# Moving the own-pair distances of a gated recurrence from GpSimd to VectorE

## The chip, the cores and the metric

The kernel runs on the eight cores of one Trainium2 chip, as one launch with no exchange between the cores. The metric is the device time of the slowest core in microseconds (us), median of several runs.

## The reference, cut to what matters

One layer of a bidirectional hybrid encoder on 512 tokens of width 2048. A normalised input is projected into many column groups. Eight of its heads are a gated linear recurrence, run forwards and backwards, whose decays come from a forget gate:

```python
f = lb + (1.0 - lb) * jax.nn.sigmoid(z)
logf = jnp.log(jnp.maximum(f, F_MIN))
k = (1.0 - lb) * jax.nn.sigmoid(-z)
...
b = jnp.cumsum(gb, axis=-2)
diff = b[:, :, :, None, :] - b[:, :, None, :, :]
decay = jnp.exp(jnp.where(tri[:, :, None], diff, NEG))
att = jnp.einsum('bhtk,bhsk,bhtsk->bhts', qb, kb, decay)
```

The other eight heads are a neighbourhood attention with a softmax. Both branches are projected back, merged by gates, projected once more, and a last gated term is added. The change concerns only the differences `diff` between cumulated logarithms of tokens that belong to the same core.

## The kernel before, in words

Each core owns 64 tokens (OWN) and computes everything that these need. The weights stream from HBM in 340 units of 512 KB (the list PLAN, built by unit_plan, lines 89 to 131). A unit is "own" (a projection of the 64 own tokens, four matmul groups of about 0.9 us in all), "z" or "key" (gate or key columns of one head for all tokens, 24 matmuls), "x" or "val" (values, after the heads). For each unit ScalarE copies the raw weights into a rounded high part (split_hi, line 524), VectorE subtracts it to get the low part (split_lo, line 757), and TensorE multiplies with both. There are six buffers for high parts, so ScalarE can be at most six units ahead of TensorE; twelve raw buffers let the loads on the SyncE queue run ahead.

The order of work is written out by hand. On every engine a loop runs over the units, and the table AT says behind which unit's split each step of each head h stands. Within one unit the steps of VectorE come in the order in which they stand in its loop. For the recurrence of head h the steps are, in their order:

- VectorE scale_z, ScalarE sigmoids, VectorE forget_floor, ScalarE logs;
- VectorE cumulate (lines 851 to 854): four scans, which write cum_w (own tokens), cum_m and cum_o (other tokens) and raise cum_ready;
- ScalarE far_decays (lines 583 to 585), behind cum_ready; VectorE far_sides (lines 883 to 886);
- GpSimd distances (line 484): six subtractions of 128x128 elements, one for each level 32, 16, 8, 4, 2, 1 of a halving of the 64 own tokens; each takes from every cumulated value in a block the value at the middle of that block, and writes lev_k. They wait for cum_ready, and for inner_done of the head before, and the last one raises dist_ready;
- ScalarE inner_decays (lines 589 and 591), behind dist_ready: absolute value and exponential over lev_k;
- VectorE level_sides (lines 874 and 878): products of lev_k with queries and keys;
- TensorE inner (line 1256) and far (lines 1276 and 1279), then VectorE sum_pairs (lines 891 and 895), TensorE fold_pairs (line 1263), VectorE place_hgrn.

For heads 2 to 6 cumulate stands at unit O1+9, where O1 is the last gate unit of that head, far_sides at O1+10, inner_decays and level_sides at O1+11. For head 0 cumulate stands at unit 12, inner_decays at 21, inner at 33; for head 1 cumulate at 47, far_decays, far_sides, inner_decays, level_sides and inner all at 52. For head 7 cumulate stands at 168, inner_decays and level_sides at 169, inner at 171.

GpSimd's own queue holds, for each head: the store of a merge gate (heads 5 to 7), distances, then the load of the attention's bias for that head (load_bias, line 472), which waits until the bias before has been used.

Of the kernel before, what the change touches and what calls it, by code (L numbers as in the profile page):

```python
# [31 lines left out]
ALU = mybir.AluOpType  # L32
# [6 lines left out]
P = 128  # L39
# [3 lines left out]
OWN = S // CORES  # L43
# [10 lines left out]
LEVELS = (32, 16, 8, 4, 2, 1)  # L54
# [82 lines left out]
O1 = [POS["z", h, 1, 1] for h in range(H)]  # L137
# [8 lines left out]
def after(units, places, **others):  # L146

    return [n + others.get(f"h{h}", places) for h, n in enumerate(units)]


AT = dict(
    scale_zm=after(Z1, 10, h0=3, h1=7, h7=2), scale_zo=after(O1, 4, h0=3), group_sigmoid=after(O1, 7, h0=1, h1=1, h7=6), sigmoids=after(O1, 6, h0=5, h1=5, h7=7), silu=after(O1, 8, h0=9, h1=1, h7=6), floor=after(O1, 6, h0=5, h1=5),
    own_keys=after(O1, 7, h0=6, h1=6, h7=6), logs=after(O1, 9, h0=8, h1=7, h7=8), cumulate=after(O1, 9, h0=8, h1=8, h7=8), far_decays=after(O1, 9, h0=12, h1=13, h7=11), inner_decays=after(O1, 11, h0=17, h1=13, h7=9),
    far_sides=after(O1, 10, h0=LAST[G_HQ] + 9 - O1[0], h1=13, h7=11), level_sides=after(PAIR, -1), inner=after(PAIR, -1, h0=0, h7=1), sum_pairs=after(PAIR, 0, h0=3, h1=2, h7=5),
    fold=after(PAIR, 0, h0=5, h1=2, h7=2), place=after(PAIR, 6, h0=9, h1=5),
    scale_keys=after(K1, 4, h0=3, h1=5, h7=3), square_keys=after(K1, 5, h0=9, h1=7), key_sums=after(ATT, 3, h0=2, h1=4, h7=0), score=after(ATT, 4, h0=2), key_norms=after(ATT, 5, h1=9, h7=9),
    scores=after(ATT, 8, h0=5, h1=9, h6=10, h7=9), soft_exp=after(ATT, 10, h0=11, h1=11, h6=12), soft_norm=after(ATT, 10, h0=11, h1=9, h6=12),
    turn_prob=after(ATT, 10, h1=12, h7=14), place_soft=after(ATT, 17, h0=14, h1=14, h7=20),
)
# [70 lines left out]
def build_program():  # L230
    nc = bass.Bass("TRN2", target_bir_lowering=False)
# [18 lines left out]
    with ExitStack() as ctx:  # L250
        def sb(name, shape, dt=F32, where=ctx):
            return where.enter_context(nc.sbuf_tensor(name, shape, dt))

        def sem(name):
            return ctx.enter_context(nc.semaphore(name))
# [66 lines left out]
        with ExitStack() as heads:  # L322
# [7 lines left out]
            cum_w = sb("cum_w", [P, 2 * (OWN + 2)], F32, heads)  # L330
# [4 lines left out]
            lev_k = sb("lev_k", [P, 2, NLEV, OWN], F32, heads)  # L335
# [32 lines left out]
        s = {n: sem(n) for n in names}  # L368
# [4 lines left out]
        TT, TS, STT = nc.vector.tensor_tensor, nc.vector.tensor_scalar, nc.vector.scalar_tensor_tensor  # L373
# [45 lines left out]
        def cum_own():  # L419
            return cum_w.rearrange("p (d t) -> p d t", d=2)[:, :, 0:OWN]  # L420
# [41 lines left out]

        @block.gpsimd
        def _(pool):
            GT = nc.gpsimd.tensor_tensor
            for dst, src in ((ident, identity), (pairs, pair_mask), (pen, penalty)):
                pool.dma_start(dst[:, :], src).then_inc(s["const_in"], 16)
            pool.dma_start(p_in[:, :, :], p_feat).then_inc(s["const_in"], 16)
            def load_bias(h):
                if h:  # L470
                    pool.wait_ge(s["s_biased"], h)
                pool.dma_start(b_in[:, :], bias[h]).then_inc(s["bias_in"], 16)

            def distances(h):

                pool.wait_ge(s["cum_ready"], h + 1)
                if h:
                    pool.wait_ge(s["inner_done"], h)
                rows = cum_w[:, 0:2 * (OWN + 1)].rearrange("p (d t) -> p d t", d=2)
                for l, half in enumerate(LEVELS):  # L480
                    n = OWN // (2 * half)
                    v, o = (v.rearrange("p d (b w) -> p d b w", w=2 * half) for v in (cum_own(), lev_k[:, :, l, :]))
                    ref = rows[:, :, half:half + (n - 1) * 2 * half + 1:2 * half].rearrange("p d (b a) -> p d b a", a=1)
                    last = GT(o, v, ref.to_broadcast([P, 2, n, 2 * half]), ALU.subtract)  # L484
                last.then_inc(s["dist_ready"], 1)

            def store_merge(n):
                pool.wait_ge(s["gate_sig"], G_MA + n)
                pool.dma_start(merge_dram[n], g_tmp[:, :]).then_inc(s["merge_stored"], 16)

            pool.wait_ge(s["const_in"], CONSTS)
            pool.wait_ge(s["rstd_ready"], 1)
            load_bias(0)
            for h in range(H):
                if G_MA < h <= G_MB + 1:
                    store_merge(h - 1 - G_MA)
                distances(h)
                if h:
                    load_bias(h)

            store_merge(3)
            pool.wait_ge(s["p_placed"], H)
            pool.wait_ge(s["placed"], H)
            pool.wait_ge(s["att_lo"], 3)
            pool.wait_ge(s["merge_stored"], 16 * 4)
            for b in range(2):
                pool.dma_start(merge[b * OWN:(b + 1) * OWN], merge_dram[2 * b:2 * b + 2].rearrange("n t c -> t n c")).then_inc(s["merge_in"], 16)
            pool.dma_start(x2[:, :], x_own).then_inc(s["xown_in"], 16)
            for n in range(4):
                pool.wait_ge(s["g_out"], n + 1)  # L510
                pool.dma_start(out[:, halves(n)], x2[:, halves(n)]).then_inc(s["out_stored"], 16)
            pool.wait_ge(s["out_stored"], 64)
# [241 lines left out]
        def _(dve):  # L754
# [85 lines left out]
            def cumulate(h):  # L840

                dve.wait_ge(s["logs_ready"], h + 1)
                if h:
                    dve.wait_ge(s["far_exp"], h)
                    dve.wait_ge(s["dist_ready"], h)
                else:
                    dve.wait_ge(s["cum_zero"], 1)
                    dve.wait_ge(s["ones_set"], 2)
                scan = nc.vector.tensor_tensor_scan
                own = cum_own()  # L850
                scan(own[:, 0][:, ::-1], zeros[:, :], sig[:, OTHERS:S][:, ::-1], 0.0, ALU.add, ALU.add)
                scan(own[:, 1], zeros[:, :], sig[:, S + NOTH:], 0.0, ALU.add, ALU.add)
                scan(cum_m[:, 1:], pen[:, 0:OTHERS], sig[:, 0:OTHERS], 0.0, ALU.add, ALU.add)
                scan(cum_o[:, 0:NOTH][:, ::-1], pen[:, OTHERS:OTHERS + NOTH][:, ::-1], sig[:, S:S + NOTH][:, ::-1],  # L854
                     cum_o[:, NOTH:NOTH + 1], ALU.add, ALU.add).then_inc(s["cum_ready"], 1)

            def own_keys(h):
                dve.wait_ge(s["sigs_ready"], h + 1)
                if h:
                    dve.wait_ge(s["levk_ready"], h)  # L860
                    dve.wait_ge(s["inner_done"], h)
                for d, o in enumerate((slice(OTHERS, S), slice(S + NOTH, S + OT0))):
                    last = TS(own_k[:, d, :], neg[:, o], dir_col(OML, h, d), None, ALU.mult)
                last.then_inc(s["ownk_ready"], 1)
# [165 lines left out]
            for u in range(STARTED, N_UNITS):  # L1030
# [36 lines left out]
                for h in range(H):  # L1067

                    if u == AT["scale_keys"][h]:
                        scale_keys(h)  # L1070
                    if u == AT["scores"][h]:
                        scores(h)
                    if u == AT["soft_norm"][h]:
                        soft_norm(h)
                    if u == AT["place_soft"][h]:
                        place_soft(h)

                    if u == AT["scale_zm"][h]:
                        scale_z(h, 0)
                    if u == AT["scale_zo"][h]:  # L1080
                        scale_z(h, 1)
                    if u == AT["silu"][h] and h - 1 in (G_HG, G_NG):
                        silu(h - 1)
                    if u == AT["floor"][h]:
                        forget_floor(h)
                    if u == AT["own_keys"][h]:
                        own_keys(h)
                    if u == AT["cumulate"][h]:
                        cumulate(h)
                    if u == AT["far_sides"][h]:  # L1090
                        far_sides(h)
                    if u == AT["level_sides"][h]:
                        level_sides(h)
                    if u == AT["sum_pairs"][h]:
                        sum_pairs(h)
                    if u == AT["place"][h] and h < H - 1:
                        place_hgrn(h)
# [413 lines left out]
```

## Time and profile before

| what | value |
|---|---|
| runs of the kernel | 690.42, 690.7, 699.9 us; median 690.7 us |
| the profiled execution's own time | 691.22 us |
| its span on the slowest core (core 6) | 689.3 us |
| spans of the eight cores | 683.3 to 689.3 us |
| mean granted TensorE clock of the cores | 0.970 to 0.978 of full speed |
| busy: TensorE / VectorE / ScalarE / GpSimd | 634.2 / 557.1 / 469.4 / 48.4 us |

All windows and rows are of core 6. Times are microseconds from the start of its span. The time of a run is about 1.9 us longer than the span of the slowest core.

### The profile page before, as it was taken

How to read it: one execution, taken by the hardware profiler on the slowest of the kernel's cores; microseconds unless marked ns; L12 is line 12 of the kernel's file. 1: busy time of each engine (PE TensorE's matmuls, PEld its weight loads, DVE VectorE, ACT ScalarE, POOL GpSimd, SP SyncE). 2: the span in 40 equal slices, each digit the busy share in tenths (PEclk: the TensorE clock that was granted, in tenths of full speed). 3: DMA queues.
4: the chain of work that ended last, by engine and by line, in shares of the span. 5: the costliest groups of instructions: out<-in, count | busy, mean ns of one | idle time of the engine just before them, and what ended most of it. 6: DMA issues, size and time to landing. Idle time of an engine off the chain costs nothing.

```text
span 689.3 us, 10761 instructions; the slowest of 8 cores (683.3 to 689.3 us)
## 1 busy us (share of the span) xinstructions
PE 634.2 (92%) x3181; PEld 484.6 (70%) x3181; DVE 557.1 (81%) x686; ACT 469.4 (68%) x595; POOL 48.4 (7%) x75
## 2 busy tenths in 40 slices
PE   2999799799999999999999998899878999997993
PEld 1777578688787887887878875788778845554451
DVE  2969699887988979969878766878889997988745
ACT  3978867768677677777776673756767866747552
POOL 1005100501001010010010200000000000000001
PEclk9999999889999999999999999999979999999998
DMA  8987899747686786775975513999999999999961
GB/s 234 340 267 253 266 301 338 247 130 258 196 279 234 241 277 240 256 277 175 306 283 198 195 49 110 321 325 236 355 311 312 340 331 322 345 314 344 343 246 30
DMA packets 52824, 179.68 MB, mean 261 GB/s; under 512 B 6096, under 2 KB 6096, under 8 KB 52704
## 3 DMA queue, kind: packets, MB, share of 16 engines
q1 hardware_dynamic: 51296, 174.11, 76.8%
q0 software_dynamic: 1472, 4.88, 2.8%
q8 instruction: 27, 0.44, 0.3%
q14 instruction: 29, 0.24, 0.1%
HBM read 177.40 MB, written 1.57 MB: 260 GB/s over the span
## 4 chain that ended last, share of the span: by engine, by line
PE 76%; DVE 7%; issue 5%; ACT 5%; POOL 3%; DMA 3%; SPq 0%; ACTq 0%; DVEq 0%; POOLq 0%
PE ps L1166 13%; PE ps L1167 11%; PE ps L1182 10%; PE ps L1183 10%; PE ps L1184 10%; PE ps L1173 6%; PE ps L1214 3%; POOL lev_k L484 3%; ACT w_hl L524 3%; PE ps L1201 2%; PE ps L1202 2%; PE ps L1203 2%; DVE w_hl L757 2%; DMA x_in<-x_feat 2%; DVE mix_hl L962 1%
## 5 line engine op out<-in xcount | busy, mean ns | idle before, releaser
L757 DVE TENSOR_TENSOR w_hl<-w_raw,w_hl 128x1024 fp32r<-128x1024 f32 (+1 forms) x258 | 298.1, 1184 | 34.0 <-ACT w_hl L524 33.3
L524 ACT ACTIVATE w_hl<-w_raw 128x1024 fp32r<-128x1024 f32 (+1 forms) x258 | 254.0, 1023 | 52.3 <-PE ps L1184 29.9
L1182 PE MATMUL ps<-h_hl,w_hl 128*128 128x512 f32 (+1 forms) x384 | 141.3, 368 | 14.2 <-DVE w_hl L757 10.7
L1183 PE MATMUL ps<-h_hl,w_hl 128*128 128x512 f32 (+1 forms) x384 | 138.5, 361 | 0.0
L1184 PE MATMUL ps<-h_hl,w_hl 128*128 128x512 f32 (+1 forms) x384 | 138.4, 360 | 0.0
L1166 PE MATMUL ps<-w_hl,h_hl 128*128 128x512 f32 x256 | 104.8, 409 | 5.0 <-DVE w_hl L757 4.9
L1167 PE MATMUL ps<-w_hl,h_hl 128*128 128x512 f32 x256 | 102.3, 400 | 0.0
L1182 PEld LDWEIGHTS ps<-h_hl,w_hl 128*128 128x128 f32 x384 | 74.3, 194 | 29.6 <-issue 18.8
L1183 PEld LDWEIGHTS ps<-h_hl,w_hl 128*128 128x128 f32 x384 | 74.3, 193 | 11.4 <-issue 1.0
L1184 PEld LDWEIGHTS ps<-h_hl,w_hl 128*128 128x128 f32 x384 | 74.2, 193 | 10.7
L1166 PEld LDWEIGHTS ps<-w_hl,h_hl 128*128 128x128 f32 x256 | 49.2, 192 | 17.7 <-issue 7.0
L1167 PEld LDWEIGHTS ps<-w_hl,h_hl 128*128 128x128 f32 x256 | 49.4, 193 | 9.4
L757 DVE TENSOR_TENSOR spare_low<-spare,w_hl 128x1024 fp32r<-128x1024 f32 (+1 forms) x49 | 50.4, 1039 | 3.6 <-ACT w_hl L524 3.5
L524 ACT ACTIVATE w_hl<-spare 128x1024 fp32r<-128x1024 f32 (+1 forms) x49 | 44.0, 910 | 6.8 <-PE ps L1173 3.9
L1214 PE MATMUL ps<-w_hl,mix_hl 128*128 128x256 f32 x256 | 38.2, 294 | 11.3 <-DVE mix_hl L962 11.3
L484 POOL TENSOR_TENSOR lev_k<-cum_w 128x128 f32<-128x128 f32 x48 | 35.6, 770 | 157.3 <-DVE cum_o L854 157.3
L1214 PEld LDWEIGHTS ps<-w_hl,mix_hl 128*128 128x128 f32 x256 | 35.0, 198 | 14.1 <-issue 13.0
L627 ACT ACTIVATE mix_hl<-ps,vec 128x512 fp32r<-128x512 f32 x32 | 22.0, 686 | 26.6 <-PE ps L1203 26.4
L540 ACT ACTIVATE tmp_both<-ps 64x512 f32<-64x512 f32 x20 | 10.8, 588 | 36.3 <-PE ps L1167 34.6
L962 DVE SCALAR_TENSOR_TENSOR mix_hl<-ps,vec,mix_hl 128x512 fp32r<-128x512 f32 x32 | 23.9, 746 | 10.3 <-ACT mix_hl L627 10.2
L1201 PE MATMUL ps<-att_h_hl,w_hl 128*128 128x512 f32 x64 | 26.0, 406 | 0.0
L1202 PE MATMUL ps<-att_h_hl,w_hl 128*128 128x512 f32 x64 | 25.7, 401 | 0.0
(217 smaller groups left out, 881.6 us busy)
## 6 DMA issues: line engine op xcount, KB each, us to landing
w_raw<-weights SPq DMA_DIRECT2D x255, 512.0 KB, 7.3
spare<-weights SPq DMA_DIRECT2D x49, 512.0 KB, 17.4
x_in<-x_feat SPq DMA_DIRECT2D x7, 512.0 KB, 14.3
w_raw<-x_tok SPq DMA_DIRECT2D x12, 256.0 KB, 8.5
spare<-x_col SPq DMA_DIRECT2D x12, 256.0 KB, 10.6
early<-weights SPq DMA_DIRECT2D x4, 512.0 KB, 11.5
both<-bias POOLq DMA_DIRECT2D x8, 128.0 KB, 3.3
merge_dram<-tmp_both POOLq DMA_DIRECT2D x4, 256.0 KB, 5.8
```

The costliest lines, as they stand in the source:

```text
L484: last = GT(o, v, ref.to_broadcast([P, 2, n, 2 * half]), ALU.subtract)
L524: A(high(u), raw(u), ACT.Copy).then_inc(s["hi_done"], 1)
L757: TT(low(u), raw(u), high(u).bitcast(F32), ALU.subtract).then_inc(s["lo_done"], 1)
L1166: MM(o, side, hi(u, halves(c)), start=first, stop=False)
L1167: mm = MM(o, side, lo(u, halves(c)), start=False, stop=last)
L1173: mm = MM(ps[0:OWN, BANKS[g][c], :], side, raw(u)[:, halves(c)], start=False, stop=last)
L1182: MM(out_ps, hi(u, c), h_hl[:, kk, 0, tok], start=kk == 0, stop=False)
L1183: MM(out_ps, hi(u, c), h_low_tiles(kk)[:, tok.start // OWN:, :], start=False, stop=False)
L1184: mm = MM(out_ps, lo(u, c), h_hl[:, kk, 0, tok], start=False, stop=kk == KT - 1)
L1201: MM(o, hi(u, c), high, start=t == 0, stop=False, skip_group_check=True)
L1202: MM(o, hi(u, c), low, start=False, stop=False, skip_group_check=True)
L1214: mm = MM(o, mix_hl[:, k % 2, h], w_hl[:, first:second + 1:second - first, c], start=k == 0 and h % 2 == 0, stop=k == KT - 1 and h % 2 == ...
```

## The change

The function distances leaves GpSimd's program and stands, with the same six subtractions, the same two waits and the same semaphore at its end, in VectorE's program. It is called behind one unit's split after the scans: AT gets a row for it, which puts it at unit 13 for head 0, 48 for head 1, O1+10 (64, 86, 108, 130, 152) for heads 2 to 6 and 169 for head 7. In VectorE's loop it stands behind cumulate and ahead of far_sides. GpSimd keeps its DMAs.

```diff
 AT = dict(
...
+    distances=after(O1, 10, h0=9, h1=9, h7=9),
...
         @block.gpsimd
         def _(pool):
-            GT = nc.gpsimd.tensor_tensor
...
-            def distances(h):
-
-                pool.wait_ge(s["cum_ready"], h + 1)
-                if h:
-                    pool.wait_ge(s["inner_done"], h)
-                rows = cum_w[:, 0:2 * (OWN + 1)].rearrange("p (d t) -> p d t", d=2)
-                for l, half in enumerate(LEVELS):
-                    n = OWN // (2 * half)
-                    v, o = (v.rearrange("p d (b w) -> p d b w", w=2 * half) for v in (cum_own(), lev_k[:, :, l, :]))
-                    ref = rows[:, :, half:half + (n - 1) * 2 * half + 1:2 * half].rearrange("p d (b a) -> p d b a", a=1)
-                    last = GT(o, v, ref.to_broadcast([P, 2, n, 2 * half]), ALU.subtract)
-                last.then_inc(s["dist_ready"], 1)
...
                     store_merge(h - 1 - G_MA)
-                distances(h)
                 if h:
                     load_bias(h)
...
+            def distances(h):
+
+                dve.wait_ge(s["cum_ready"], h + 1)
+                if h:
+                    dve.wait_ge(s["inner_done"], h)
...
+                    last = TT(o, v, ref.to_broadcast([P, 2, n, 2 * half]), ALU.subtract)
+                last.then_inc(s["dist_ready"], 1)
...
                         cumulate(h)
+                    if u == AT["distances"][h]:
+                        distances(h)
                     if u == AT["far_sides"][h]:
                         far_sides(h)
```

## Rows read from the trace of the kernel before

**Rows 1.** The page's 40 slices, 17.2 us each: TensorE's busy tenths

```profile
PE   2999799799999999999999998899878999997993
```

**Rows 2.** The chain that ended last: start us, us, what; its GpSimd pieces

```profile
59.24 12.13 POOL lev_k L484 x6
...
121.30 9.49 POOL lev_k L484 x6
```

**Rows 3.** TensorE: its two long gaps (timeline), and one long window's busy times

```profile
75.65 0.47 PE L1166 MATMUL ps<-w_hl,h_hl 128*128 128x512 f32 x1 [4.32 <-DVE w_hl L757]
...
135.24 1.55 PE L1256 MATMUL ps<-lev_q,lev_k 128*64 128x64 f32 x24 [3.82 <-DVE lev_k L878]
...
150.00:390.00 240.00, 240.00 (x1308) 196.25 (x1307) 200.58 (x253) 174.47 (x208) 15.32 (x38) 1.00 0.73 245
```

**Rows 4.** Timelines in head 0: GpSimd's first subtraction, VectorE, ScalarE

```profile
59.24 10.31 POOL L484 TENSOR_TENSOR lev_k<-cum_w 128x128 f32<-128x128 f32 x1 [13.74 <-DVE cum_o L854]
...
59.02 10.27 DVE L757 TENSOR_TENSOR w_hl<-w_raw,w_hl 128x1024 fp32r<-128x1024 f32 x9
74.28 3.50 DVE L757 TENSOR_TENSOR w_hl<-w_raw,w_hl 128x1024 fp32r<-128x1024 f32 x3 [4.99 <-ACT w_hl L524]
...
71.45 0.84 ACT L589 ACTIVATE lev_k<-lev_k 128x768 f32<-128x768 f32 x1 [4.27 <-POOL lev_k L484]
```

**Rows 5.** Timelines in head 1: GpSimd's second subtraction, VectorE, ScalarE

```profile
122.44 6.24 POOL L484 TENSOR_TENSOR lev_k<-cum_w 128x128 f32<-128x128 f32 x1
...
130.04 0.48 DVE L886 TENSOR_TENSOR far_q<-far_q,q_t 128x128 f32<-128x128 f32 x1
...
130.87 0.85 ACT L589 ACTIVATE lev_k<-lev_k 128x768 f32<-128x768 f32 x1 [4.03 <-POOL lev_k L484]
```

**Rows 6.** Windows: busy PE, PEld, DVE, ACT, POOL; then clock, DMA share, GB/s

```profile
76.00:80.00 4.00, 4.00 (x12) 3.09 (x11) 3.59 (x5) 3.60 (x6) 0.00 (x0) 0.57 0.99 286
84.00:88.00 4.00, 4.00 (x24) 3.09 (x23) 4.00 (x5) 3.90 (x5) 0.00 (x0) 1.00 0.42 118
136.00:140.00 4.00, 4.00 (x33) 3.60 (x30) 3.66 (x6) 2.94 (x3) 0.55 (x1) 0.50 0.02 4
140.00:144.00 4.00, 4.00 (x13) 3.27 (x12) 3.80 (x5) 1.72 (x2) 0.00 (x0) 0.50 0.44 122
```

**Rows 7.** TensorE's timeline after a shorter gap, and the matmul that follows

```profile
520.63 1.18 PE L1214 MATMUL ps<-w_hl,mix_hl 128*128 128x256 f32 x8 [1.16 <-DVE mix_hl L962]
521.65 0.28 PE L1201 MATMUL ps<-att_n_hl,w_hl 128*128 128x256 f32 x1
```

**Rows 8.** VectorE's timeline: a product of the added operation's size, and its successor

```profile
164.60 0.28 DVE L886 TENSOR_TENSOR far_q<-far_q,q_t 128x128 f32<-128x128 f32 x1
164.81 1.21 DVE L757 TENSOR_TENSOR w_hl<-w_raw,w_hl 128x1024 fp32r<-128x1024 f32 x1
```

**Rows 9.** What VectorE waited for, 59.0 to 168.6: us in total, times, longest

```profile
DVE w_hl L757 <- ACT w_hl L524: 7.8, 3, 5.0
DVE lev_q L874 <- ACT lev_k L591: 2.4, 1, 2.4
DVE sig L837 <- ACT sig L572: 1.3, 2, 0.7
DVE cum_w L851 <- ACT sig L577: 1.0, 1, 1.0
```

**Rows 10.** Timelines, heads 2 and 3: VectorE's steps, TensorE's matmuls on their result

```profile
167.59 0.96 DVE L878 TENSOR_TENSOR lev_k<-lev_k,own_k 128x768 f32<-128x768 f32 x1
...
170.40 0.92 PE L1256 MATMUL ps<-lev_q,lev_k 128*64 128x64 f32 x24
...
211.56 0.67 DVE L883 SCALAR_TENSOR_TENSOR far_m<-neg,lbw,far_m 128x448 f32<-128x448 f32 x1
...
215.47 0.96 DVE L878 TENSOR_TENSOR lev_k<-lev_k,own_k 128x768 f32<-128x768 f32 x1
...
217.95 0.80 PE L1256 MATMUL ps<-lev_q,lev_k 128*64 128x64 f32 x21
```

More of the change, by code:

```diff
@@ L152 @@
     scale_zm=after(Z1, 10, h0=3, h1=7, h7=2), scale_zo=after(O1, 4, h0=3), group_sigmoid=after(O1, 7, h0=1, h1=1, h7=6), sigmoids=after(O1, 6, h0=5, h1=5, h7=7), silu=after(O1, 8, h0=9, h1=1, h7=6), floor=after(O1, 6, h0=5, h1=5),
-    own_keys=after(O1, 7, h0=6, h1=6, h7=6), logs=after(O1, 9, h0=8, h1=7, h7=8), cumulate=after(O1, 9, h0=8, h1=8, h7=8), far_decays=after(O1, 9, h0=12, h1=13, h7=11), inner_decays=after(O1, 11, h0=17, h1=13, h7=9),
+    own_keys=after(O1, 7, h0=6, h1=6, h7=6), logs=after(O1, 9, h0=8, h1=7, h7=8), cumulate=after(O1, 9, h0=8, h1=8, h7=8), distances=after(O1, 10, h0=9, h1=9, h7=9), far_decays=after(O1, 9, h0=12, h1=13, h7=11), inner_decays=after(O1, 11, h0=17, h1=13, h7=9),
     far_sides=after(O1, 10, h0=LAST[G_HQ] + 9 - O1[0], h1=13, h7=11), level_sides=after(PAIR, -1), inner=after(PAIR, -1, h0=0, h7=1), sum_pairs=after(PAIR, 0, h0=3, h1=2, h7=5),
@@ L855, in cumulate @@
                      cum_o[:, NOTH:NOTH + 1], ALU.add, ALU.add).then_inc(s["cum_ready"], 1)
+            def distances(h):
+                dve.wait_ge(s["cum_ready"], h + 1)
+                if h:
+                    dve.wait_ge(s["inner_done"], h)
+                rows = cum_w[:, 0:2 * (OWN + 1)].rearrange("p (d t) -> p d t", d=2)
+                for l, half in enumerate(LEVELS):
+                    n = OWN // (2 * half)
+                    v, o = (v.rearrange("p d (b w) -> p d b w", w=2 * half) for v in (cum_own(), lev_k[:, :, l, :]))
+                    ref = rows[:, :, half:half + (n - 1) * 2 * half + 1:2 * half].rearrange("p d (b a) -> p d b a", a=1)
+                    last = TT(o, v, ref.to_broadcast([P, 2, n, 2 * half]), ALU.subtract)
+                last.then_inc(s["dist_ready"], 1)
             def own_keys(h):
```

## The prediction

> **What bounds the kernel now.** I read the page's slices first: TensorE is busy nine tenths or more almost everywhere in the first 380 us, except in the 5th and the 8th slice, which have 7 [rows 1]. Then the chain that ended last: GpSimd does 7% of the busy share and yet stands in the chain with its six subtractions of head 0 (12.13 us) and of head 1 (9.49 us), in just those slices, and for no other head [rows 2]. Then TensorE's own gaps: 4.32 us ahead of 75.65, released by a split of VectorE, and 3.82 us ahead of 135.24, released by the level products. From 150 to 390 it has no gap at all [rows 3]. So for heads 2 to 6 TensorE is the bound, and only the two gaps can be won; head 7 comes last.
>
> Where do they come from? In head 0 the first subtraction takes 10.31 us, from 59.24 to 69.55; VectorE runs nine splits without a break from 59.02 to 69.29 [rows 4]. In head 1 the second takes 6.24 us and ends only as such a row of VectorE instructions ends [rows 5]. GpSimd is held up while VectorE is busy with two-input work; the subtraction itself takes about 0.4 us (12.13 less 10.31, over the other five). ScalarE then waits for GpSimd, 4.27 us to 71.45 and 4.03 us to 130.87 [rows 4, 5]; its next splits stand behind that wait, VectorE is idle 4.99 us for want of them [rows 4], or 2.4 us for the exponentials [rows 9], and TensorE behind VectorE.
>
> The gaps cost more than their length. After the first the granted clock is 0.57 from 76 to 80; after the second 0.50 from 136 to 144: half of full speed, 1.2 instead of 2.4 GHz [rows 6]. Lost: 0.43 x 4 = 1.7 us and 0.50 x 8 = 4.0 us. All in all 4.3 + 1.7 + 3.8 + 4.0 = 13.8 us of TensorE hang on these two waits. That is the ceiling.
>
> **The change, part by part.** Removed: 48 subtractions on GpSimd, and with them both long waits. GpSimd's bias loads and gate stores no longer stand behind distances; they wait for semaphores that other engines raise later, so nothing there gets earlier that matters, or later. Cost nothing.
>
> Added: six subtractions of 128x128 on VectorE for each head. The nearest row is the product of the same size: 0.28 us, but its successor starts 0.21 us after it [rows 8]. Six in a row: 6 x 0.21 = 1.26 us a head. Bounds: the lower end is that 0.21, since no row of this width passes faster; the upper is GpSimd's own 0.40, in case blocks as narrow as two elements hurt: 2.4 us a head. I take 1.26.
>
> The Trainium skill speaks against so many small tiles: VectorE: DVE Perf Modes, The TRN2 errata, says that an operation on SBUF pays a fixed price per instruction, and its tensor_tensor formula, (N+151)/0.96, gives an estimate of 0.29 us for 128 elements. The row's duration agrees (0.28), but its successor does not wait it out. By the formula the six would take 1.74 us, and the gain below would be 1.4 us less over three heads.
>
> The added waits: cum_ready is raised by VectorE's own scans, one split earlier; inner_done of the head before was raised long ago. Behind the six stand, on VectorE, far_sides, the next splits and level_sides; on ScalarE inner_decays, then the next splits.
>
> Head 0. VectorE's nine splits move by 1.26 to end at 70.55. ScalarE was free at 71.45 - 4.27 = 67.18 and takes the two exponential steps at once (1.7 us); its next split then is ready at about 69.9. So VectorE goes on at 70.55 instead of 74.28: 4.99 - 1.26 = 3.7 us won. TensorE, which ran dry at 71.33, waits some 0.5 us in place of 4.32, too short to lose its clock if rows 7 hold (1.16 us idle, and the next matmul takes the usual 0.28).
>
> Head 1. The distances stand at unit 48, so four splits come 1.26 us later, and TensorE, which follows about 0.4 us behind VectorE here, waits about 0.9 us for one of them. ScalarE goes on at 130.87 - 4.03 = 126.84 and has the decays at 128.5. VectorE's far_sides ended at 130.52; with 1.26 more, and without GpSimd beside it (0.48 against 0.28 for the same product [rows 5, 8], and as much again in the two before it), at about 131.2. There the 2.4 us idle [rows 9] end. Level products ready at 133.2 instead of 135.1: VectorE wins 1.9, and TensorE's 3.82 us become about 0.9 + 1.1, each no longer than the gap that cost no clock [rows 7]. I count the 4.0 us of slow clock as won, too.
>
> Head 2. TensorE could now be early by 3.7 + 1.9 + 4.0 = 9.6 us or a little more. But VectorE is early by only 3.7 + 1.9 = 5.6, and pays 1.26 once more: 4.3. It gets back the short waits in this stretch that came from ScalarE holding back for TensorE: of the 7.8 us behind splits 5.0 are counted and one of 2.2 stays (ScalarE's far_decays stand ahead of that split), which leaves 0.6; with some 1.5 of the 1.3 + 1.0 behind the gates, about 2 us [rows 9]. So its products are ready about 6.4 us early. Before, they lay ready at 168.55 and TensorE took them at 170.40 [rows 10]: 1.9 us of slack are used up. 6.4 + 1.9 = 8.3 us: VectorE, not TensorE, sets the gain, with a gap of one to one and a half us ahead of these matmuls.
>
> Heads 3 to 6. With the six ahead of far_sides (211.56), far_sides (1.13), one split (1.13) and two products (2.0) behind them, the level products end at 211.56 + 1.26 + 1.13 + 1.13 + 2.0 + 0.1 = 217.2, against 217.95 where TensorE takes them [rows 10]. Slack 0.8 us: no gap. The cover is gone from 2.0 us for the six on. Head 7: VectorE waits for keys there first, decays come 0.9 us later, and TensorE takes them over 9 us after they are ready; nothing. Everything after the heads starts from TensorE's progress and shifts as a whole.
>
> Sum, against the profiled execution: 691.2 - 8.3 = 682.9. That execution is 0.5 us over the median of the runs shown, 690.7; on their scale 682.4. Rounded to the side of a dearer instruction: 682.7.
>
> **The rivals.** (1) The clock falls all the same. Head 1 keeps two waits of about 1 us within some 6 us and head 2 another; no row shows the clock after two so near each other. If it falls for as long as in rows 6, 2 to 4 us go, and with six at up to 2.4 us (three heads x 1.1 = 3.4) the gain shrinks to 2 to 5 us: 686 to 689.
>
> (2) The loads take it back. The DMA share is 0.99 from 76 to 80, and TensorE's earlier units need weights earlier; against it stands the share of 0.42 from 84 to 88 [rows 6], a hole that came from the stall and would be filled. If the loads were full, head 0's part would be lost: about 4 us left, 687.
>
> (3) VectorE becomes the bound of every head. Place: the level products of heads 3 to 6. It decides from 2.0 us for the six on, that is 0.34 us each; at 0.6 us each they take 3.6, TensorE waits 1.6 us in each of heads 3 to 6 and loses as much in clock each time, 4 x 3.2 = 12.8 us, while the gain shrinks to 8.3 - 3 x 2.3 = 1.4: about 702, slower than before. For it: VectorE is busy 200.6 of these 240 us already [rows 3]. Against it: the price of rows 8.
>
> (4) More than counted: VectorE's other short waits go as well and TensorE keeps its full clock; then up to the ceiling of 13.8 less the 1.26 x 2 that VectorE must do: 11 us, 680.
>
> (5) The change does nothing: if the long subtractions were GpSimd's own slowness and the decays waited for something else anyway. Both waits name GpSimd [rows 4, 5], so hardly.
>
> **How the numbers follow.** Forecast 0.55; rival (1) 0.2; (2) 0.05; (3) 0.04; (4) 0.13; (5) 0.03. The range 679 to 688 holds the forecast, (4), (2) and most of (1). A measurement of this kernel tells about 2% (13.8 us) from no change, which happens to be the ceiling: faster by more 0.06, slower by more 0.02, within 0.92.
>
> **What would show it.** In the changed profile: no long wait of ScalarE ahead of line 589 in heads 0 and 1; VectorE's gap of 5 us near 70 gone; TensorE's two gaps down to about 0.5 and 2 x 1 us, the clock at 1.0 near 75 and 135; subtractions that start 0.21 us apart; a gap of one to one and a half us in head 2 ahead of the level matmuls; none in heads 3 to 6. Wrong if those heads show gaps, if the subtractions lie over 0.34 us apart, or if the clock falls.

## The result and the profile after

The changed kernel takes 684.68 us (median of four runs, 683.62 to 685.50). Its ratio to the kernel before is 0.9914, 95% interval 0.9889 to 0.9939: 5.9 us faster, between 4.2 and 7.7, which is less than 2%. Forecast were 682.7 us, from a gain of 8.3. In some executions the cores of a die run at a lower clock and end late; all times here leave those out, and since every run of the kernel before in the second series was of that kind, the four kernels of that series are compared with one another.

The page of the changed kernel first: its span, the busy times, then TensorE's busy tenths and its granted clock in 40 slices. The slowest core is now core 3, not core 6.

```profile
span 683.2 us, 10761 instructions; the slowest of 8 cores (675.1 to 683.2 us)
...
PE 630.6 (92%) x3181; PEld 480.0 (70%) x3181; DVE 564.5 (83%) x734; ACT 470.6 (69%) x595; POOL 12.7 (2%) x27
...
PE   2999999999999999999999987999788999997993
...
PEclk9999999999999999999999999999979999999998
```

The two sevens of [rows 1] are gone. The 48 instructions have changed engines, and GpSimd is almost empty.

Where the six subtractions stand now: VectorE's timeline of core 3 in heads 0, 1 and 2, with what runs behind them (in this kernel the splits are line 742 on VectorE and 509 on ScalarE).

```profile
59.47 1.19 DVE L742 TENSOR_TENSOR w_hl<-w_raw,w_hl 128x1024 fp32r<-128x1024 f32 x1
60.59 1.28 DVE L852 TENSOR_TENSOR lev_k<-cum_w 128x128 f32<-128x128 f32 x6
61.80 4.62 DVE L742 TENSOR_TENSOR w_hl<-w_raw,w_hl 128x1024 fp32r<-128x1024 f32 x4
...
119.72 1.29 DVE L852 TENSOR_TENSOR lev_k<-cum_w 128x128 f32<-128x128 f32 x6
120.93 3.48 DVE L742 TENSOR_TENSOR w_hl<-w_raw,w_hl 128x1024 fp32r<-128x1024 f32 x3
...
151.84 0.59 DVE L839 TENSOR_TENSOR_SCAN cum_o<-pen,cum_o,sig 128x192 f32<-128x192 f32 x1
154.67 1.23 DVE L742 TENSOR_TENSOR w_hl<-w_raw,w_hl 128x1024 fp32r<-128x1024 f32 x1 [2.23 <-ACT w_hl L509]
155.81 1.30 DVE L852 TENSOR_TENSOR lev_k<-cum_w 128x128 f32<-128x128 f32 x6
157.02 0.68 DVE L881 SCALAR_TENSOR_TENSOR far_m<-neg,lbw,far_m 128x448 f32<-128x448 f32 x1
```

Each six takes 1.21 us from its start to the next instruction's (61.80 - 60.59, and the same twice more): 0.20 us apiece. In head 2 they begin at 155.81, although the scans were over at 152.43 (151.84 and 0.59): a split stands ahead of them, and VectorE waits 2.23 us for it.

ScalarE's exponentials of the level decays, by its timeline in the same three heads: the waits of 4.27 and 4.03 us for GpSimd [rows 4, 5] are gone, and head 2 has one of 1.68 us for VectorE, behind that split.

```profile
67.54 0.83 ACT L574 ACTIVATE lev_k<-lev_k 128x768 f32<-128x768 f32 x1
...
122.90 0.83 ACT L574 ACTIVATE lev_k<-lev_k 128x768 f32<-128x768 f32 x1
...
157.20 0.85 ACT L574 ACTIVATE lev_k<-lev_k 128x768 f32<-128x768 f32 x1 [1.68 <-DVE lev_k L852]
```

TensorE's gaps in core 3, by its timeline. There is none near 75. Between the seventh row and the eighth stand two more at head 7, of 2.40 and 0.41 us, which all or most cores of both kernels have.

```profile
97.92 0.47 PE L1166 MATMUL ps<-w_hl,h_hl 128*128 128x512 f32 x1 [0.99 <-DVE w_hl L742]
...
122.28 0.47 PE L1166 MATMUL ps<-w_hl,h_hl 128*128 128x512 f32 x1 [0.86 <-DVE w_hl L742]
129.51 0.92 PE L1256 MATMUL ps<-lev_q,lev_k 128*64 128x64 f32 x24 [0.75 <-DVE lev_k L876]
137.09 0.30 PE L1263 MATMUL ps<-own_a,fold 128*64 128x64 f32 x2 [0.21 <-DVE own_a L893]
...
156.15 0.47 PE L1182 MATMUL ps<-h_hl,w_hl 128*128 128x512 f32 x1 [0.62 <-DVE w_hl L742]
162.15 0.92 PE L1256 MATMUL ps<-lev_q,lev_k 128*64 128x64 f32 x24 [0.31 <-DVE lev_k L876]
177.65 0.36 PE L1182 MATMUL ps<-h_hl,w_hl 128*128 128x256 f32 x1 [0.60 <-DVE w_hl L742]
...
427.18 1.39 PE L1214 MATMUL ps<-w_hl,mix_hl 128*128 128x256 f32 x8 [4.24 <-DVE mix_hl L960]
```

And windows of core 3 (busy PE, PEld, DVE, ACT, POOL; then granted clock, DMA share, GB/s): the clock is at 1.00, the 2.4 GHz level, where [rows 6] had 0.57 and 0.50, and heads 3 to 6 run without a gap.

```profile
76.00:80.00 4.00, 4.00 (x19) 3.34 (x18) 3.83 (x4) 3.97 (x4) 0.00 (x0) 1.00 0.95 338
...
136.00:140.00 4.00, 3.79 (x21) 2.96 (x20) 4.00 (x5) 1.87 (x3) 0.00 (x0) 1.00 0.86 265
140.00:144.00 4.00, 4.00 (x19) 3.33 (x18) 3.97 (x6) 1.92 (x2) 0.00 (x0) 1.00 0.62 223
...
200.00:390.00 190.00, 190.00 (x1034) 155.91 (x1033) 161.18 (x225) 135.55 (x162) 3.72 (x7) 1.00 0.77 241
```

Single cores differ by up to 2.4 us as early as head 0, so gains are best read as a mean over the eight. The table gives the mean start of the level matmuls (line 1256 in the two kernels) of a head in the profiled executions, worked out from the eight timelines of each kernel, and the mean end of TensorE; the rows below the first two are the experiments. Executions that are alike up to a head still differ by up to 0.7 us in these means (169.3 and 168.6 at head 2, before and e8_before_loads).

| kernel | head 0 | head 1 | head 2 | head 3 | head 7 | end |
|---|---|---|---|---|---|---|
| before | 94.3 | 134.6 | 169.3 | 215.9 | 407.9 | 675.4 |
| changed | 89.4 | 128.3 | 161.0 | 208.7 | 400.4 | 668.2 |
| a0_again (changed) | 88.9 | 127.8 | 160.5 | 208.2 | 399.9 | 668.0 |
| e1_heads01 | 89.3 | 128.2 | 160.6 | 207.3 | 399.5 | 665.5 |
| e2_heads27 | 94.6 | 134.8 | 169.4 | 216.7 | 408.5 | 674.6 |
| e3_pause | 91.0 | 131.4 | 163.7 | 210.4 | 402.3 | 669.7 |
| e4_clock | 93.2 | 134.0 | 166.3 | 213.0 | 404.9 | 672.3 |
| e5_double | 90.3 | 130.6 | 164.2 | 213.3 | 406.3 | 673.4 |
| e6_gap | 89.1 | 128.0 | 160.3 | 207.0 | 399.0 | 665.7 |
| e7_loads | 89.2 | 128.1 | 160.8 | 208.5 | 400.2 | 664.1 |
| e8_before_loads | 94.3 | 134.6 | 168.6 | 215.3 | 407.3 | 670.6 |
| e9_gap_loads | 89.4 | 128.3 | 160.7 | 207.3 | 399.3 | 663.0 |
| e10_heads01_loads | 89.0 | 128.0 | 160.3 | 207.0 | 399.2 | 662.5 |

The changed kernel gains 4.9, 6.3 and 8.3 us up to heads 0, 1 and 2. Then 1.1 us are lost in every core before head 3 (7.2), and in these two executions the mean keeps that to its end (7.2). Core 3, which ends last in the changed kernel, keeps less: its level matmuls of head 7 are 8.1 us earlier than core 3's own of before, and its end 5.4 us. One execution of each says little on the end, though: over 29 runs of the kernel before and 8 of the changed one the mean of the cores' spans falls by 6.4 us (685.2 to 678.8) and the slowest core's by 6.5 (688.7 to 682.1), so what is missing to 7.2 is missing in the mean as well.

### The profile page after: what moved, and what is told of

The parts are those of the page before. It is cut to its first block, busy times and chain, and to the rows that moved or that the text cites. A ratio compares the mean times of both kernels' runs of the same rounds, so it can differ in the third digit from the quotient of the medians.

```text
span 683.2 us, 10761 instructions; the slowest of 8 cores (675.1 to 683.2 us)
## 1 busy us (share of the span) xinstructions
PE 630.6 (92%) x3181; PEld 480.0 (70%) x3181; DVE 564.5 (83%) x734; ACT 470.6 (69%) x595; POOL 12.7 (2%) x27
## 4 chain that ended last, share of the span: by engine, by line
PE 75%; DVE 10%; issue 6%; ACT 5%; DMA 3%; SPq 0%; ACTq 0%; DVEq 0%; POOL 0%; POOLq 0%
PE ps L1166 13%; PE ps L1167 11%; PE ps L1182 10%; PE ps L1183 10%; PE ps L1184 10%; PE ps L1173 6%; PE ps L1214 3%; DVE w_hl L742 3%; ACT w_hl L509 3%; PE ps L1201 2%; PE ps L1202 2%; PE ps L1203 2%; DMA x_in<-x_feat 2%; DVE mix_hl L960 1%; DMA w_raw<-weights 1%
## 5 line engine op out<-in xcount | busy, mean ns | idle before, releaser
L1166 PE MATMUL ps<-w_hl,h_hl 128*128 128x512 f32 x256 | 103.7, 405 | 2.0 <-DVE w_hl L742 1.8
L1167 PE MATMUL ps<-w_hl,h_hl 128*128 128x512 f32 x256 | 101.2, 395 | 0.0
L1166 PE MATMUL ps<-w_hl,y_hl 128*128 128x512 f32 x52 | 21.5, 413 | 0.5 <-DVE w_hl L742 0.5
## 6 DMA issues: line engine op xcount, KB each, us to landing
both<-bias POOLq DMA_DIRECT2D x8, 128.0 KB, 4.1
```

Source lines behind the costliest of these rows:

```text
L1166: MM(o, side, hi(u, halves(c)), start=first, stop=False)
L1167: mm = MM(o, side, lo(u, halves(c)), start=False, stop=last)
```

## The experiments

Theory: GpSimd's subtractions are not slow by themselves, they are held out while VectorE runs a row of splits; two heads carry the gain; half of it is clock; and what is missing to the forecast lies with VectorE in head 2 and with the loads behind the heads. The first series (the kernel before beside it: 690.65 us) was on the first half of that.

**e1_heads01.** The change for heads 0 and 1 alone.

```diff
 (GpSimd)
-                distances(h)
+                if h not in (0, 1):
+                    distances(h)
 (VectorE)
+                    if h in (0, 1) and u == AT["distances"][h]:
+                        distances(h)
```

> Distances on VectorE for heads 0 and 1 alone, on GpSimd for heads 2 to 7. Theory (the gain is made in heads 0 and 1 alone; in head 2 the six only cost VectorE, which is still behind, 1.3 us): the four small gaps of TensorE behind head 1 (0.2 + 0.6 + 0.3 + 0.6 us in the changed kernel) shrink by about 1.3, time 684.7 - 1.3 = 683.4. Rival (the gain is spread over all heads, since GpSimd and VectorE get in each other's way everywhere): 687 or more.

Measured: 681.32 us, ratio 0.9850 (0.9806 to 0.9895). Two heads give all of the gain, and more than the change in all eight. In the table the kernel stands with the changed one up to head 2 and is 1.4 us ahead of it at head 3: GpSimd's six in the middle heads cost TensorE next to nothing, VectorE's cost it one microsecond, once. Its lead at the end is larger, 2.7 us in the table for 0.9 at head 7; that part arises behind the heads.

**e2_heads27.** The other six heads alone.

```diff
 (GpSimd)
-                distances(h)
+                if h not in (2, 3, 4, 5, 6, 7):
+                    distances(h)
 (VectorE)
+                    if h in (2, 3, 4, 5, 6, 7) and u == AT["distances"][h]:
+                        distances(h)
```

> The counterpart: VectorE for heads 2 to 7, GpSimd for heads 0 and 1. Theory: the two long gaps of TensorE (4.3 and 3.8 us) and the half clock behind them are all there; in head 2 the 1.3 us are covered by 1.9 us of slack; time as before, 690.5, within 1 us. Rival of the spread gain: 688 or less.

Measured: 691.19 us, ratio 1.0010 (0.9980 to 1.0041): no gain. In the table it loses 0.7 us between heads 2 and 3 and has nothing else to show.

**e3_pause.** The subtractions stay on GpSimd, but VectorE stands still for them in heads 0 and 1. The rival was that GpSimd is slow for a reason of its own.

```diff
 (VectorE, behind the scans)
                         cumulate(h)
+                        if h < 2:
+                            dve.wait_ge(s["dist_ready"], h + 1)
```

> The kernel before, but in heads 0 and 1 VectorE waits behind its scans until GpSimd's distances are done. Theory (GpSimd is kept out while VectorE issues two-input instructions without a break): GpSimd's six take 2.2 to 2.4 us in both heads, as they do in heads 2 to 6, instead of 12.1 and 9.5; VectorE stands still for about 2.5 us where the change makes it work 1.3; time about 684.7 + 2 x 1.2 = 687. Rival (GpSimd's first subtractions of a program are slow by themselves, say for fetching their code): VectorE stands still for 10 us or more in head 0, TensorE's gap there grows to 6 us or more, time 694 or more.

Measured: 684.07 us (683.4 to 684.3), ratio 0.9891 (0.9840 to 0.9942), some 3 us better than expected; why was not tried. In the table it ends 1.5 us behind the changed kernel, in time it stands between that kernel's two series (683.35 and 684.68). GpSimd's timeline of core 3 in heads 0 and 1, and VectorE's row behind the pause:

```profile
59.05 2.21 POOL L484 TENSOR_TENSOR lev_k<-cum_w 128x128 f32<-128x128 f32 x6 [13.74 <-DVE cum_o L854]
118.23 2.22 POOL L484 TENSOR_TENSOR lev_k<-cum_w 128x128 f32<-128x128 f32 x6 [56.97 <-DVE cum_o L854]
```

```profile
61.43 13.71 DVE L757 TENSOR_TENSOR w_hl<-w_raw,w_hl 128x1024 fp32r<-128x1024 f32 x12 [2.53 <-POOL lev_k L484]
```

The same six on the same engine take 2.21 us in place of 12.13 and 9.49 [rows 2]. A wait of 2.53 us, put in by hand, saves GpSimd some 10 in head 0: the kernel before lost its time to two engines at once, not to the engine that had the work. The rival is dead. The kernel before shows the same without a pause: in head 2 (core 6) the six fall into 2.23 us in which VectorE waits for ScalarE, and take 2.20 us, as they do in heads 3 to 6.

```profile
160.47 2.20 POOL L484 TENSOR_TENSOR lev_k<-cum_w 128x128 f32<-128x128 f32 x6 [20.51 <-DVE cum_o L854]
...
162.49 1.26 DVE L757 TENSOR_TENSOR w_hl<-w_raw,w_hl 128x1024 fp32r<-128x1024 f32 x1 [2.23 <-ACT w_hl L524]
```

**e4_clock.** The kernel before, with matmuls that nobody reads (into a PSUM bank that is overwritten later) where TensorE would stand idle: 18 in head 0, 16 in head 1. The waits stay, only the clock is kept.

```diff
+            def keep_clock(n):
+                if n == 16:
+                    pe.wait_ge(s["masked"], 1)
+                for _ in range(n):
+                    MM(ps[:, INNER_BANK, :], h_hl[:, 0, 0, 0:P], h_hl[:, 0, 0, :], start=True, stop=True, skip_group_check=True)
 (TensorE, ahead of the two waits)
+                if u == LAST[G_HQ]:
+                    keep_clock(18)
...
+                        if h == 1:
+                            keep_clock(16)
```

> The kernel before, with 18 and 16 idle matmuls of 128x512, whose result nobody reads, ahead of the two places where TensorE waits in heads 0 and 1: they fill 4.1 and 3.6 us of its gaps of 4.3 and 3.8 us, so that only the clock changes. Theory: the granted clock stays at 1.0 behind both; head 0's 1.7 us are not won, since VectorE is the bound there; head 1's 4.0 are won up to what VectorE has in hand, about 3.5; time 687. Rival (half clock costs nothing, since TensorE would wait for VectorE anyway): 690.5. If the idle matmuls don't hold the clock, nothing changes either, and the clock in the rows says so.

Measured: 687.31 us, ratio 0.9945 (0.9923 to 0.9967), 3.3 to 3.8 us faster. Windows of its core 7 where [rows 6] had the fallen clock; GpSimd's six of head 0 still take 12.12 us:

```profile
76.00:80.00 4.00, 4.00 (x18) 3.07 (x17) 3.93 (x5) 3.95 (x5) 0.00 (x0) 1.00 1.03 352
...
136.00:140.00 4.00, 4.00 (x28) 3.53 (x28) 3.66 (x5) 4.00 (x5) 0.55 (x1) 1.00 0.13 23
140.00:144.00 4.00, 3.78 (x25) 3.17 (x25) 3.80 (x6) 2.20 (x4) 0.00 (x0) 1.00 1.02 295
```

```profile
58.99 12.12 POOL L484 TENSOR_TENSOR lev_k<-cum_w 128x128 f32<-128x128 f32 x6 [13.74 <-DVE cum_o L854]
```

With the waits behind both gaps left in, the clock alone is worth 3 to 4 us. Most of it appears between heads 1 and 2 (in the table 0.6 us gained up to head 1, 3.0 up to head 2), where [rows 6] showed eight microseconds at half speed. It is less than the 1.7 + 4.0 us that the prediction counted as lost clock; VectorE keeps its old pace in this kernel, and whether that is what limits it was not tried.

The second series asked for the missing microseconds. In it the changed kernel itself was run again.

> The changed kernel itself beside the three below. By the theory 684.7 us again, and the core that ends last need not be core 3: it is the one whose first weights of the value stage come latest, a TensorE wait of 3 to 4 us in front of line 1214. The rival, that the change has made core 3 slower by itself, expects core 3 to end last again.

Measured: 683.35 us. In its four runs the slowest core was 3, 2, 0 and 1: no core is slow by itself. In the profiled one core 3 ends last with a wait of 3.04 us ahead of line 1214, while cores 0 and 1 wait 3.57 us there, so that wait is not all that decides.

**e5_double.** Each of the six made twice, the second time into room that is free then.

```diff
+                dve.wait_ge(s["pair_sum"], h)
...
                     last = TT(o, v, ref.to_broadcast([P, 2, n, 2 * half]), ALU.subtract)
+                    again = lev_q[:, l * 2 * OWN:(l + 1) * 2 * OWN].rearrange("p (d b w) -> p d b w", d=2, w=2 * half)
+                    TT(again, v, ref.to_broadcast([P, 2, n, 2 * half]), ALU.subtract)
```

> The changed kernel with each of the six subtractions made twice, the second time into unused room. Theory (VectorE sets the pace from head 1 on, and has some 0.8 us of slack in each of heads 3 to 6): about 1.25 us more in each of heads 0 to 2, of which 2 to 3 reach TensorE, and 0.4 us in each of heads 3 to 6, so 3 to 5 us later than the changed kernel, 688 to 690. Rival (VectorE's time behind the scans is free, and what was lost after head 2 has another cause): within 1 us of the changed kernel.

Measured: 688.84 us, 5.5 more than the changed kernel beside it, a little above the 3 to 5 expected. TensorE's gaps in core 3, heads 1, 2 and 3:

```profile
123.26 0.47 PE L1169 MATMUL ps<-w_hl,h_hl 128*128 128x512 f32 x1 [2.08 <-DVE w_hl L742]
...
164.34 0.92 PE L1259 MATMUL ps<-lev_q,lev_k 128*64 128x64 f32 x24 [1.53 <-DVE lev_k L879]
...
213.87 0.92 PE L1259 MATMUL ps<-lev_q,lev_k 128*64 128x64 f32 x24 [0.36 <-DVE lev_k L879]
```

The gap of 0.86 becomes 2.08 and that of 0.31 becomes 1.53: what VectorE is given there, 1.22 us, TensorE waits to the last tenth. In heads 3 to 6 each head is 0.6 us longer, so 1.22 - 0.6, about 0.6 us, is the slack that the changed kernel leaves in them; the prediction had 0.8.

**e6_gap.** The subtractions of heads 2 to 6 one unit earlier, right behind the scans.

```diff
-distances=after(O1, 10, h0=9, h1=9, h7=9)
+distances=after(O1, 9, h0=9, h1=9, h7=9)
```

> The changed kernel with the subtractions of heads 2 to 6 put one unit earlier, right behind their scans and ahead of the conversion that VectorE waits for there. Theory (the four small waits ahead of head 3 are VectorE's 1.26 us put behind a conversion that is late already): the steps from head 2's level products to head 3's falls from 47.7 to 46.7 us as in the kernel with heads 0 and 1 alone, and the time falls by about 1 us, to 683.5. Rival (the 1.26 us are lost wherever they stand): no change, 684.7.

Measured: 681.53 us, 1.8 less than the changed kernel. VectorE's timeline of core 3 in head 2: the six fall into the time in which VectorE waits for ScalarE's half of the split.

```profile
149.80 0.59 DVE L839 TENSOR_TENSOR_SCAN cum_o<-pen,cum_o,sig 128x192 f32<-128x192 f32 x1
150.57 1.30 DVE L852 TENSOR_TENSOR lev_k<-cum_w 128x128 f32<-128x128 f32 x6 [0.17 <-DVE cum_o L839]
152.62 1.23 DVE L742 TENSOR_TENSOR w_hl<-w_raw,w_hl 128x1024 fp32r<-128x1024 f32 x1 [0.76 <-ACT w_hl L509]
```

The wait of 2.23 us is down to 0.76, with 1.3 us of work in it, and of TensorE's gaps the 0.31 at head 2's level matmuls and the 0.60 behind them are gone. From head 2 to head 3 the table has 46.7 us, as in the kernel before (46.6), where the changed kernel has 47.7. So the 1.1 us were the place of the six, not their price.

**e7_loads.** The early loads of a later stage are asked for two tiles of x later.

```diff
-EARLY = {POS["own", G_B, k]: POS["x", 0, 2 + 2 * k] for k in range(4)}
+EARLY = {POS["own", G_B, k]: POS["x", 0, 4 + 2 * k] for k in range(4)}
```

Ahead of the first early load SyncE waits for head 7's last projection (line 459), 26.2 us in core 3 of both kernels, and all later loads of the value stage stand behind it. SyncE's queue in core 3 of the changed kernel, and ScalarE's first split that needs such a load:

```profile
387.81 0.33 SPq L445 DMA_DIRECT2D w_raw<-weights  x1
388.72 0.33 SPq L443 DMA_DIRECT2D w_raw<-x_tok  x1
415.26 0.33 SPq L445 DMA_DIRECT2D early<-weights  x1
415.68 0.38 SPq L445 DMA_DIRECT2D w_raw<-weights  x1
```

```profile
423.57 1.06 ACT L509 ACTIVATE w_hl<-w_raw 128x1024 fp32r<-128x1024 f32 x1 [6.07 <-DMA w_raw<-weights]
```

That is the wait behind TensorE's 4.24 us at 427.18. By the timelines of all cores the gap ahead of line 1214 is 3.27 us in cores 3 and 6 of before, which end last, and 4.24 in core 3 of the changed kernel; in the others it lies between 0.5 and 3.6 us.

> The changed kernel with the four early loads (line 174) asked for two tiles of x later, so that two weight tiles of the value stage are loaded ahead of the point at which the load queue stops for head 7's last projection. Theory (the slowest core is set by a wait of 3 to 4 us for those weights, which differs from core to core): the wait ahead of line 1214 goes or falls below 1 us in every core, the spread of the spans over the cores narrows from 8 to under 5 us, and the time falls by 3 to 5 us, to 680 to 682. Rival (the wait only moves to the next tile, as the loads are late as a whole): 684 to 685.

Measured: 677.88 us, 5.5 less than the changed kernel, and the cores' spans in the profiled execution lie between 673.9 and 676.5. SyncE's queue and ScalarE's split in core 3:

```profile
387.68 0.33 SPq L445 DMA_DIRECT2D w_raw<-weights  x1
...
399.79 0.33 SPq L445 DMA_DIRECT2D w_raw<-weights  x1
...
413.31 0.33 SPq L445 DMA_DIRECT2D early<-weights  x1
413.72 0.38 SPq L445 DMA_DIRECT2D w_raw<-weights  x1
```

```profile
415.56 1.06 ACT L509 ACTIVATE w_hl<-w_raw 128x1024 fp32r<-128x1024 f32 x1
```

Two weight tiles are now asked for ahead of the stop, ScalarE no longer waits, and no core has a gap of 0.4 us or more ahead of line 1214. With it goes the slow clock behind it: 0.90 from 420 to 430 and 0.93 from 430 to 440 in core 3 of the changed kernel, 1.00 in both here; the dip ahead of them, 0.83 from 410 to 420, stays with 0.90 and 0.93 from 400 to 420.

The third series (11 runs of the kernel before, 690.72 us) put the parts together.

**e8_before_loads.** The kernel before with that one line.

> The kernel before with the early loads asked for two tiles of x later (the one line of e7_loads). With the wait for the value stage's first weights gone in both, the change alone stands between this kernel and e7_loads (677.9 us). Theory (the change is worth 7 to 8 us through the heads in every core, and the loads behind the heads took some of it back in the slowest core): 685 to 686 us. Rival (what the change is worth on the slowest core is 5.9 us, loads or not): 683.8 us.

Measured: 685.70 us, ratio 0.9922 (0.9910 to 0.9934). Against the 677.88 of e7_loads in the second series the change is worth 7.8 us once the loads are out of the way; by the mean of the slowest core's span over the runs (683.3 and 676.0 us) 7.3.

**e9_gap_loads** is e6_gap with the line of e7_loads, **e10_heads01_loads** is e1_heads01 with it.

> The kernel of e6_gap (subtractions of heads 2 to 6 right behind the scans) with the loads of e7_loads. If the two gains are in different places and add: 1.1 us below e7_loads, 676.8 us. If both fill the same slack: 677.9 us.

> The kernel of e1_heads01 (VectorE for heads 0 and 1, GpSimd for the rest) with the loads of e7_loads. By the level of head 3 in e1_heads01 and e6_gap the two stand alike, so 676.8 us as e9_gap_loads; if GpSimd's 2.2 us in the middle heads cost VectorE something that it does not show there, 677.5 us or more.

Measured: 676.38 us, ratio 0.9794 (0.9781 to 0.9807), and 676.90 us, ratio 0.9798 (0.9785 to 0.9810). Both are 14 us below the kernel before and beat both kernels of this study; they are alike within 0.5 us, so from head 2 on it hardly matters which engine has the six, if VectorE does them where it would wait anyway.

## Why the prediction was right and where it failed

- **The cause.** Held: e3 shows GpSimd's six at 2.21 us with VectorE still, e1 and e2 that heads 0 and 1 carry the gain. Rival (5) is out.
- **The price of the six.** Forecast 1.26 us a head, measured 1.21, in all three heads shown. The 1.74 us by the formula of the Trainium skill (VectorE: DVE Perf Modes, The TRN2 errata) did not come; the successor's start, not the duration of a row, was the right thing to read. Rival (3) falls with it.
- **Head 0.** VectorE's idle 4.99 us and TensorE's 4.32 are gone; the forecast had some 0.5 us left. At 76 to 80 the clock is 1.00.
- **Head 1.** Forecast two gaps of about 0.9 and 1.1 us and no loss of clock; measured 0.86 and 0.75 and a clock of 1.00. Rival (1) is out in this kernel, and e4 shows that the clock's share was real.
- **Head 2: a step that failed.** Forecast were products 6.4 us earlier and 1.9 us of slack used up, 8.3 us in all, with a gap of 1 to 1.5 us. By the means over the cores the products (the last of level_sides) end 6.7 us earlier (160.7 for 167.4), the time from there to the first level matmul falls from 1.85 to 0.26 us, and the sum is 8.3; that it fits to the tenth is luck, given the 0.7 us between executions. The gap is 0.31 us, behind one of 0.62. That VectorE sets the gain held (e5: 1.22 us more on VectorE, 1.22 us more for TensorE). What failed is to take this slack as won for good. Head 3 never had as much: there the same time was 0.63 us and is 0.26, the products end 6.9 us earlier (208.4 for 215.3), and of the 8.3 us 7.2 arrive: this term was too large by 1.1 us. The working looked for what covers the six in heads 3 to 6 and not for what they do behind a split for which VectorE already waits. e6 wins the 1.1 us back by the place alone; there head 3's products end at 206.3 and lie ready 0.66 us ahead of TensorE again. Rival (4), more than counted, did not come: with the six so placed, e9 is 8.0 us ahead of e8 at head 3 (207.3 and 215.3 by the same mean).
- **Heads 3 to 6.** No gap from 200 to 390, as forecast, and each head takes 47.5 us in both kernels. But the slack of 0.8 us came from a misreading: 217.95 [rows 10] is the bulk of the level matmuls, and the first two of them start at 217.06 in the same trace, for which the forecast 217.2 would have been late. In the changed kernel the first two start 0.26 us behind the products, as in heads 1 and 2, where TensorE waits for them; by e5 a head can take up about 0.6 us more. The first two of head 3, core 6 of before, then core 3 of the changed kernel with its products:

```profile
217.06 0.33 PE L1256 MATMUL ps<-lev_q,lev_k 128*64 128x64 f32 x2
...
208.65 0.96 DVE L876 TENSOR_TENSOR lev_k<-lev_k,own_k 128x768 f32<-128x768 f32 x1
...
209.87 0.33 PE L1256 MATMUL ps<-lev_q,lev_k 128*64 128x64 f32 x2
```

- **After the heads: the other step that failed.** "Everything after the heads starts from TensorE's progress and shifts as a whole" did not hold. What comes next waits 0.5 to 4.2 us, by core and execution, for the value stage's first weights, behind a load queue that stops. In the profiled executions core 3 went from 8.1 us to 5.4 there; over all runs 6.5 us are left on the slowest core and 6.4 in the mean, 5.9 in the change's own comparison. With that wait gone the change is worth 7.3 to 7.8 us (e7, e8), about the 7.2 of head 3. Rival (2) had the loads, but at 76 to 80 us, where nothing of the kind shows. The prediction had read TensorE's waits to the end of the heads, and took what follows over without reading them.
- **Not settled.** The interval of the change's own comparison, 4.2 to 7.7 us, holds the 7.2 us of head 3. Moving the loads is worth 5.3 us on the slowest core of the kernel before (688.7 to 683.3) and 6.1 in the changed one (682.1 to 676.0); whether these 0.8 us, which the loads would take back, are more than the scatter of a few runs, the runs don't tell. Why the weights reach some cores four microseconds later than others was not tried either.

## What to carry to other kernels

Slack that a gain uses up at one place counts only as far as the next place has it too: here 1.6 us at head 2 and 0.4 at head 3. When a stage's own working is done, read on to the end along the slowest core: a gain is measured where the last core ends, and a load queue that stops for one event (here 26.2 us for four tiles that are used much later) can cost 5 to 6 us by itself (e7, e8) and help decide which core that is. Work that moves to a busy engine should be put where that engine already waits; its price is the same a unit later, but behind the wait it was paid almost in full (1.1 of 1.21 us, e6). And where one instruction takes 10 us in one head and the same work 2.2 us in another, ask what ran beside it before asking for a faster engine: a pause of 2.5 us did here nearly what moving the work did.

## What the runs showed of the hardware

GpSimd was not held up for the length of one VectorE instruction but for a whole row of them: its first subtraction took 10.31 us beside nine back-to-back splits [rows 4], six took 2.21 us with VectorE stopped (e3), 0.37 us apiece. The Trainium skill (SBUF — State Buffer, Who interferes with whom) says that a VectorE instruction with two inputs in SBUF contends with a GpSimd instruction that reads SBUF, because its second input comes over a read interface that the two share. The 10.31 us beside splits, which have two inputs, agree; that a row of them left no opening is what [rows 4] add. It was not so beside every VectorE instruction: in head 1 the last four subtractions passed in 2.14 us (128.64 to 130.78), mostly beside far_sides, and VectorE was slowed there (0.48 us for 0.28 [rows 5, 8]). What decides between the two was not tried.

Matmuls that do nothing were enough to keep the granted clock at 1.00 through two waits (e4), and the clock had fallen to 0.57 and 0.50 without them [rows 6]. Gaps of 0.86 and 0.75 us, 7 us apart, left it at 1.00 in the changed kernel.
